# Down projection of an encoder block: gated features stationary, 512 output features moved at a time, the residual turned ahead of it

## The chip, the cores and the metric

The kernel runs on one core of a Trainium2 chip. The metric is the device time of one execution in microseconds (us); three executions of the kernel before are known, and the profile is of one more. Beside TensorE (PE) work VectorE (DVE), ScalarE (ACT), GpSimd (POOL) and SyncE (SP), whose queue issues the weight loads. Each has its own program and waits at semaphores.

## What is computed

One layer of an encoder block on 512 tokens with 1024 features, float32. The part around the change is the second half, the gated feed-forward with 2816 hidden features, which are 22 tiles of 128:

```
h = rms_norm(x, norm2_gain) * (1 + sc2) + sh2
a, b = split(h @ w_up)                  # 512 x 2816 each
a = dwconv3(a) + ffn_conv_b
y = (gelu(a) * b) @ w_down              # 2816 -> 1024
out = x + g2 * y                        # g2: one factor per output feature
```

Every float32 product is made of three products of a high and a low part: `w_hi*x_hi + w_hi*x_lo + w_lo*x_hi`.

## The kernel before

Activations lie with features in the partitions and the 512 tokens along the row: `xT` (the residual, 8 tiles of 128 x 512), `h_hi`/`h_lo`, and, after the gate, `g_hi`/`g_lo` (22 tiles). A matmul keeps a 128 x 128 piece of weights stationary and moves 512 tokens past it, so that a PSUM bank holds 128 output features in its rows and 512 tokens in its columns.

Weights come in pieces numbered n = 0 to 61: 24 of the mixer, 4 of its output projection, 22 of the up projection (`P_UP` = 28 on), 12 of the down projection (`P_DOWN` = 50 on). A piece is 256 output features (two units, u = 0, 1) by up to 8 tiles of 128 input features, and there are two slots for pieces. For each piece SP loads it into `w_raw` (L347) when POOL is done with the slot's last piece; ACT waits until TensorE is done with the piece two earlier and writes the rounded high parts, `high` (L546, two instructions); POOL writes the rests, `low` (L450, two instructions); and TensorE, in `pair`, waits for each unit's low part and issues three matmuls for each input tile.

The up projection's first two pieces (28 and 29) are written out by hand, each in two halves of 256 tokens (`up_half`), so that they can begin while the second half of the norm is still being made. Then a loop of ten turns on TensorE does pieces 30 to 49. ACT and DVE have a loop of eleven turns for the same. A turn of ACT's (L783) first copies two finished banks to `pad_f` (L787), which is what lets TensorE write those banks again (`a_free`); then it makes the high parts of the next turn's first piece; then squares and tanh for the GELU, each waiting for DVE; then the high parts of the second piece. DVE's turn makes the convolution, the GELU and the gate, and ends with the two tiles of `g_hi` and `g_lo` (L1556, L1557).

The down projection takes 256 output features at a time, in three pieces of 8, 8 and 6 input tiles, four times over. When a unit's 128 x 512 bank is done, DVE makes `bank * gate + xT` with the gate as one factor per partition (L1565), TensorE turns the result by four 128 x 128 transposes, which `turn_out` (L1131) issues between the matmuls of a later piece, ACT copies the turned bank to SBUF (L805) and issues its store (L809). For the last unit of all, that row of steps comes behind the last matmul.

Of the kernel before, what the change touches and what calls it, by code (L numbers as in the profile page):

```python
# [46 lines left out]
def encoder_block(nc, x, c, w_ada, b_ada, norm1_gain, w_in, conv_w, q_gain, k_gain, sink, w_o,  # L47
                  norm2_gain, w_up, ffn_conv_w, ffn_conv_b, w_down, out):
    fp32, f32r = mybir.dt.float32, mybir.dt.float32r
    ALU, ACT, AX = mybir.AluOpType, mybir.ActivationFunctionType, mybir.AxisListType  # L50
    MUL, ADD, SUB, MAX = ALU.mult, ALU.add, ALU.subtract, ALU.max

    P = 128
    S, D = x.shape[1], x.shape[2]
    KT = D // P
    NB = S // P
# [4 lines left out]
    FF = w_down.shape[1]  # L61
    FT = FF // P
    PC = 2 * P
# [16 lines left out]
    P_WO = P_MIX + NM * KV  # L80
    P_UP = P_WO + D // PC
    P_DOWN = P_UP + 2 * (FF // PC)
    CH = [8, 8, FT - 16]
    P_END = P_DOWN + len(CH) * (D // PC)


    PA_C, PA_B, PA_G1, PA_G2, PA_CW = 0, KT, 7 * KT, 8 * KT, 9 * KT
# [10 lines left out]
    wi, wo, wu, wd = k_rows(w_in), k_rows(w_o), k_rows(w_up), k_rows(w_down)  # L98
    out_v = out[0].rearrange("(b p) n -> p b n", p=P)

    ctx = ExitStack()
    with ctx:
# [3 lines left out]
        def sem(name):  # L106
            return ctx.enter_context(nc.semaphore(name))
# [3 lines left out]
        start = ExitStack()  # L111
# [27 lines left out]
        g_hi = sb("g_hi", [P, FT, S], f32r, into=channel)  # L139
        g_lo = sb("g_lo", [P, FT, S], f32r, into=channel)  # L140
# [6 lines left out]
        xT = sb("xT", [P, KT, S])  # L147
        w_raw = sb("w_raw", [P, 2, 8, PC])
        w_hi = sb("w_hi", [P, 2, 2, 8, P], f32r)
        w_lo = sb("w_lo", [P, 2, 2, 8, P], f32r)  # L150
        par = sb("par", [P, ROWS1 + ROWS2])
        mod = sb("mod", [P, 6 * KT])
        amp = sb("amp", [P, 2, KT])
        c_act = sb("c_act", [P, 2, KT])
        ident = sb("ident", [P, P])
        ones = sb("ones", [P, P])
# [4 lines left out]
        a_buf = sb("a_buf", [P, 2, S])  # L161
# [23 lines left out]
        ada_in = [sem(f"ada_in{k}") for k in range(2)]  # L185
        w_in_slot = [sem(f"w_loaded{s}") for s in range(2)]
        third_in = sem("third_loaded")
        out_dma = [sem(f"out_stored{s}") for s in range(2)]
        const_done = sem("const_done")
        dist_done = sem("dist_done")  # L190
        bias_done = sem("bias_done")
# [58 lines left out]
        def slot_of(n):  # L250

            return n % 2 if n < P_UP else 2 if n == P_UP else (n + 1) % 2

        def raw(n):
            return third_raw[:, :, :] if slot_of(n) == 2 else w_raw[:, slot_of(n), :, :]
# [75 lines left out]
            return 4 * g + 2 * "UB".index(kind) + u + 1  # L331
        STEPS_UP = 8

        block = ctx.enter_context(nc.Block())


        @block.sync
        def _(sp):
            def load(i, per, n, src):

                if n == P_UP:
                    sp.wait_ge(s_done, KV * NB * HG)
                    sp.dma_start(raw(n), src).then_inc(third_in, 16)
                    return
                if n >= 2:
                    sp.wait_ge(lo_ready, at(i, 2 * per, 2 * n - 2))
                sp.dma_start(raw(n)[:, 0:src.shape[1], :], src).then_inc(w_in_slot[slot_of(n)], 16)  # L347

            def parameters():

# [84 lines left out]
            with sp.Fori(1, 3) as i1:  # L435
                i = i1 - 1
                for n in range(6):
                    q, k0 = n // 3, 8 * (n % 3)
                    load(i, 6, P_DOWN + n, wd[:, k0:k0 + CH[n % 3], bass.ds(i1 * (2 * PC) + (q - 2) * PC, PC)])


        @block.gpsimd
# [89 lines left out]
        def _(act):  # L532
# [243 lines left out]
            for m in range(2 * KT):  # L776
# [3 lines left out]
                if m == 4:  # L780
                    root(None, 0, 3 + KV, 2, 1, 2)

            with act.Fori(0, FF // PC) as j:  # L783
                U = 2 * P_UP
                for u in range(2):
                    act.wait_ge(units_done, j * 4 + (U + u + 1))
                    act.activation(pad[u][:, 1:S + 1], bank[2 + u][:, :], ACT.Copy).then_inc(a_free, 1)  # L787
                high(j, 2, P_UP + 2)
                for u in range(2):
                    act.wait_ge(conv_done, j * 2 + (u + 1))  # L790
                    act.activation(b_buf[:, u, :], a_buf[:, u, :], ACT.Square).then_inc(f_sq, 1)
                for u in range(2):
                    act.wait_ge(z_done, j * 2 + (u + 1))
                    act.activation(b_buf[:, u, :], b_buf[:, u, :], ACT.Tanh,
                                   scale=GELU_C * GELU_S).then_inc(f_th, 1)
                high(j, 2, P_UP + 3)

            def store(q):

                stage = stages[q % 2]  # L800
                if q >= 2:
                    act.wait_ge(out_dma[q % 2], 32)
                for u in range(2):
                    act.wait_ge(yt_done, 2 * q + u + 1)
                    act.activation(stage[:, :, u * P:(u + 1) * P],  # L805
                                   bank[4 + 2 * (q % 2) + u][:, :].rearrange("p (b n) -> p b n", b=NB),
                                   ACT.Copy).then_inc(a_free, 1)
                    act.wait_ge(a_free, 2 + 2 * FF // PC + 2 * q + u + 1)
                    act.dma_start(out_v[:, :, q * PC + u * P:q * PC + (u + 1) * P],  # L809
                                  stage[:, :, u * P:(u + 1) * P]).then_inc(out_dma[q % 2], 16)  # L810

            stages = [b_buf[:, :, :].rearrange("p u s -> p (u s)").rearrange("p (b n) -> p b n", b=NB),
                      pad_f[:, 0:2 * S].rearrange("p (b n) -> p b n", b=NB)]
            for n in range(P_DOWN, P_END):
                if n + 2 < P_END:
                    high(None, 0, n + 2)
                if n == P_DOWN + 4:
                    store(0)
                if n == P_DOWN + 6:
                    store(1)  # L820
                if n == P_DOWN + 10:
                    store(2)
            store(3)
            for s in range(2):
                act.wait_ge(out_dma[s], 64)


        @block.tensor
        def _(pe):
# [208 lines left out]
            def pair(i, per, n, banks, rhs, kn=8, k_off=0, first=True, last=True, between=None):  # L1038

                for u in range(2):  # L1040
                    pe.wait_ge(lo_ready, at(i, 2 * per, 2 * n + u + 1))
                    for k in range(kn):
                        mm = tile_k(n, u, k, banks[u], rhs, k_off, first and k == 0, last and k == kn - 1)
                        if between and (u, k) == (1, 3):
                            between()
                    mm.then_inc(units_done, 1)
# [69 lines left out]
            for k in range(KT):  # L1116
                up_half(P_UP + 1, 4, 1, k)

            with pe.Fori(0, FF // PC - 1) as j:
                pe.wait_ge(a_free, j * 2 + 4)  # L1120
                pair(j, 2, P_UP + 2, (2, 3), h_parts)
                pe.wait_ge(b_free, j * 2 + 4)
                pair(j, 2, P_UP + 3, (4, 5), h_parts)

            def turn_out(i, q, u):

                pe.wait_ge(ffn_tiles, i * 4 + (FT + 2 * q + u + 1))

                pe.wait_ge(a_free, i * 4 + (2 + FT - 2 + 2 * q))
                for b in range(NB):  # L1130
                    mm = pe.transpose(bank[4 + 2 * q + u][:, b * P:(b + 1) * P],  # L1131
                                      (a_buf, y_buf)[q][:, u, b * P:(b + 1) * P], ident[:, :])
                mm.then_inc(yt_done, 1)

            for i in range(2):
                for q in range(2):
                    for cc in range(3):
                        if cc == 0:
                            pe.wait_ge(ffn_tiles, i * 4 + (FT - 2 + 2 * q))
                        if cc == 2:  # L1140
                            pe.wait_ge(ffn_tiles, FT)
                        between = None
                        if cc == 2:
                            def between(i=i, q=q):
                                turn_out(i, q, 0)
                        elif cc == 0 and i + q:
                            def between(i=i, q=q):
                                turn_out(*((i, 0) if q else (i - 1, 1)), 1)
                        pair(i, 6, P_DOWN + 3 * q + cc, (2 * q, 2 * q + 1), g_parts, kn=CH[cc], k_off=8 * cc,
                             first=cc == 0, last=cc == 2, between=between)  # L1150
            turn_out(1, 1, 1)


        @block.vector
        def _(dve):
# [401 lines left out]
                    dve.tensor_tensor(lo, y_buf[:, u, :], hi, SUB).then_inc(ffn_tiles, 1)  # L1557
                steps.leave(FF // PC)

            with dve.Fori(0, 2) as i:  # L1560
                for q in range(2):
                    for u in range(2):
                        f = 2 * q + u
                        dve.wait_ge(units_done, i * 12 + (2 * P_DOWN + 6 * q + 4 + u + 1))
                        dve.scalar_tensor_tensor((a_buf, y_buf)[q][:, u, :], bank[2 * q + u][:, :],  # L1565
                                                 mod[:, bass.ds(i * 4 + (5 * KT + f), 1)],
                                                 xT[:, bass.ds(i * 4 + f, 1), :].rearrange("p a n -> p (a n)"),
                                                 MUL, ADD).then_inc(ffn_tiles, 1)


def square_add(dve, f, sum_done, y_buf, b_buf, ADD):
# [32 lines left out]
```

## Time and profile before

| | |
|---|---|
| three executions | 805.38, 806.92, 809.6 us; median 806.92 |
| the profiled execution | 808.3 us by its own time, a span of 806.2 us in the trace, so 2.1 us lie around the span |
| mean granted TensorE clock | 0.995 of 2.4 GHz |
| busy in the span | PE 774.8, DVE 515.6, ACT 374.2, POOL 374.2 us |
| up projection's loop on TensorE | 460.18 to 677.81 us from the span's start |
| down projection on TensorE | 677.81 to 801.0 us, then 5.2 us to the span's end |

Busy time of TensorE overlaps, since matmuls are pipelined; what a matmul costs in a stream is the distance from its start to the next one's start, called its pitch below. The trace gives starts, durations, and for idle time what ended it.

### The profile page before, as it was taken

To read this page: it belongs to the slowest core of one execution; us is meant where nothing else is said; L and a number is where in the kernel's file an instruction comes from. 1 tells how busy PE (TensorE), PEld (TensorE's weight loads), DVE (VectorE), ACT (ScalarE), POOL (GpSimd) and SP (SyncE) were. 2 spreads that over 40 slices of the span, in tenths; PEclk is the share of its full clock that TensorE was granted. 3 is DMA by queue.
4 is the path that set the end of the run, shared out by engine and by line. 5 is a ranking of instruction groups with operands and counts; after the bars stand their busy time and mean duration, and the time that the engine had idled before them with its cause. 6 is when DMAs were issued, how large, how long until landed. Compare 5 with 4: busy or idle time off the path is not lost.

```text
span 806.2 us, 10380 instructions
## 1 busy us (share of the span) xinstructions
PE 774.8 (96%) x3709; PEld 644.4 (80%) x3709; DVE 515.6 (64%) x722; ACT 374.2 (46%) x664; POOL 374.2 (46%) x223
## 2 busy tenths in 40 slices
PE   3889999999999999999999999999999999999997
PEld 3677787788888888878889988888888888888886
DVE  5847876658765976686638799888888988000000
ACT  7665467455654575556524454434443343112220
POOL 2774423343453345244863255554444555444340
PEclk9999999999999999999999999999999999999999
DMA  8943342243414341533143042223333322323311
GB/s 301 381 146 116 134 155 78 72 164 131 158 54 181 131 157 52 184 130 108 57 150 105 4 154 85 75 100 104 104 104 104 98 75 76 104 92 118 131 52 40
DMA packets 83279, 96.03 MB, mean 119 GB/s; under 512 B 2674, under 2 KB 77610, under 8 KB 83242
## 3 DMA queue, kind: packets, MB, share of 16 engines
q1 hardware_dynamic: 79018, 93.44, 34.0%
q10 hardware_dynamic: 4224, 2.10, 0.8%
q8 instruction: 23, 0.38, 0.2%
q14 instruction: 14, 0.11, 0.0%
HBM read 93.43 MB, written 2.10 MB: 118 GB/s over the span
## 4 chain that ended last, share of the span: by engine, by line
PE 85%; DVE 9%; ACT 3%; issue 2%; DMA 1%; SPq 0%; DVEq 0%
PE bank L832 25%; PE bank L833 25%; PE bank L834 25%; PE bank L964 2%; PE bank L992 2%; PE bank L975 2%; DVE acc L1283 1%; DVE bank L1195 1%; DVE pt_lo L1347 1%; DMA ada<-in_w_ada_dram 1%; DVE a_buf L1371 1%; DVE sm L1333 1%; DVE prob L1326 1%; PE bank L881 1%; PE bank L880 1%
## 5 line engine op out<-in xcount | busy, mean ns | idle before, releaser
L832 PE MATMUL bank<-h_hi,w_hi 128*128 128x512 f32 (+1 forms) x760 | 294.8, 388 | 2.3 <-DVE q_st L1245 2.3
L833 PE MATMUL bank<-h_lo,w_hi 128*128 128x512 f32 (+1 forms) x760 | 292.4, 385 | 0.0
L834 PE MATMUL bank<-h_hi,w_lo 128*128 128x512 f32 (+1 forms) x760 | 292.2, 384 | 0.0
L450 POOL TENSOR_TENSOR w_lo<-w_raw,w_hi 128x1024 fp32r<-128x1024 f32 x76 | 194.8, 2585 | 195.4 <-ACT w_hi L546 188.1
L457 POOL TENSOR_TENSOR w_lo<-w_raw,w_hi 128x512 fp32r<-128x512 f32 x88 | 123.8, 1428 | 181.1 <-ACT w_hi L546 181.1
L546 ACT ACTIVATE w_hi<-w_raw 128x1024 fp32r<-128x1024 f32 x120 | 122.5, 1052 | 100.4 <-PE bank L834 100.4
L832 PEld LDWEIGHTS bank<-h_hi,w_hi 128*128 128x128 f32 x760 | 143.4, 189 | 30.0 <-issue 2.7
L834 PEld LDWEIGHTS bank<-h_hi,w_lo 128*128 128x128 f32 x760 | 143.6, 189 | 28.7
L833 PEld LDWEIGHTS bank<-h_lo,w_hi 128*128 128x128 f32 x760 | 143.7, 189 | 26.5
L832 PE MATMUL bank<-g_hi,w_hi 128*128 128x512 f32 x176 | 69.2, 393 | 0.0
L834 PE MATMUL bank<-g_hi,w_lo 128*128 128x512 f32 x176 | 68.6, 390 | 0.0
L833 PE MATMUL bank<-g_lo,w_hi 128*128 128x512 f32 x176 | 68.5, 389 | 0.0
L685 ACT ACTIVATE pt_hi<-bank 128x512 fp32r<-128x512 f32 x40 | 22.1, 593 | 59.4 <-PE bank L975 59.3
L1283 DVE SCALAR_TENSOR_TENSOR acc<-ada,c_act,acc 128x1024 f32<-128x1024 f32 x28 | 44.1, 1576 | 0.4
L787 ACT ACTIVATE pad_f<-bank 128x512 f32<-128x512 f32 x22 | 13.1, 599 | 66.1 <-PE bank L834 66.1
L1326 DVE SCALAR_TENSOR_TENSOR prob<-bank,sm,bias 128x256 f32<-128x256 f32 (+1 forms) x64 | 32.1, 542 | 17.5 <-PE bank L964 17.5
L671 ACT ACTIVATE prob<-prob,sm 128x256 f32<-128x256 f32 (+1 forms) x64 | 35.2, 555 | 14.1 <-DVE sm L1336 14.1
L1557 DVE TENSOR_TENSOR g_lo<-y_buf,g_hi 128x512 f32 x22 | 37.9, 1720 | 4.3 <-DVE g_hi L1556 3.0
L1565 DVE SCALAR_TENSOR_TENSOR y_buf<-bank,mod,xT 128x512 f32<-128x512 f32 x4 | 3.0, 751 | 58.7 <-PE bank L834 58.7
L834 PEld LDWEIGHTS bank<-g_hi,w_lo 128*128 128x128 f32 x176 | 33.0, 188 | 7.0
L1347 DVE TENSOR_TENSOR pt_lo<-bank,pt_hi 128x512 fp32r<-128x512 f32 x40 | 26.1, 685 | 19.5 <-ACT pt_hi L685 19.5
L832 PEld LDWEIGHTS bank<-g_hi,w_hi 128*128 128x128 f32 x176 | 33.1, 188 | 6.7
(186 smaller groups left out, 1056.9 us busy)
## 6 DMA issues: line engine op xcount, KB each, us to landing
w_raw<-in_w_in_dram SPq DMA_DIRECT2D x23, 1024.0 KB, 5.1
w_raw<-in_w_up_dram SPq DMA_DIRECT2D x21, 1024.0 KB, 4.9
ada<-in_w_ada_dram SPq DMA_DIRECT2D x32, 512.0 KB, 6.0
ada<-in_w_ada_dram SPq DMA_DIRECT2D x32, 256.0 KB, 6.3
w_raw<-in_w_down_dram SPq DMA_DIRECT2D x8, 1024.0 KB, 4.7
w_raw<-in_w_o_dram SPq DMA_DIRECT2D x4, 1024.0 KB, 4.9
w_raw<-in_w_down_dram SPq DMA_DIRECT2D x4, 768.0 KB, 4.2
x_nat<-in_x_dram SPq DMA_DIRECT2D x4, 512.0 KB, 5.2
```

Of the source, the lines that this page charges most:

```text
L450: pool.tensor_tensor(lo_of(n, u), raw(n)[:, :, u * P:(u + 1) * P], hi_of(n, u), SUB).then_inc(lo_ready, 1)
L457: ins = pool.tensor_tensor(lo_of(n, u)[:, k, :], raw(n)[:, k, u * P:(u + 1) * P], hi_of(n, u)[:, k, :], SUB)
L546: act.activation(hi_of(n, u), raw(n)[:, :, u * P:(u + 1) * P], ACT.Copy).then_inc(hi_ready, 1)
L671: act.activation(prob[:, b % 2, h, 0:w], prob[:, b % 2, h, 0:w], ACT.Exp, bias=sm[:, 1, b, h:h + 1], accum_out=sm[:, 3, b, h:h + 1]).then_ ...
L685: act.activation(pt_hi[:, t % 2, :], bank[TB[t % 2]][:, :], ACT.Copy).then_inc(pt_h, 1)
L832: pe.matmul(dst, w_h, rhs_hi, start=first, stop=False)
L833: pe.matmul(dst, w_h, rhs_lo, start=False, stop=False)
L834: return pe.matmul(dst, w_l, rhs_hi, start=False, stop=last)
L1283: dve.scalar_tensor_tensor(acc[:, :], ada[:, k % 2, :], c_act[:, 0, k:k + 1], acc[:, :], MUL, ADD).then_inc(ada_done, 1)
L1326: dve.scalar_tensor_tensor(prob[:, b % 2, h, 0:w], bank[SC[h % 2]][:, 0:w], sm[:, 6, b, h:h + 1], bias[:, h, c0:c0 + w], MUL, ADD).then_in ...
L1347: dve.tensor_tensor(pt_lo[:, t % 2, :], bank[TB[t % 2]][:, :], pt_hi[:, t % 2, :], SUB).then_inc(t_free, 1)
L1557: dve.tensor_tensor(lo, y_buf[:, u, :], hi, SUB).then_inc(ffn_tiles, 1)
```

## The change

The roles in the down projection are exchanged. The stationary operand is now 128 tokens of a gated feature tile, `g_hi[:, k, tokens]`, and 512 output features of `w_down` move past it, as two runs of 256 columns that lie 1024 elements apart in `w_hi` (the slot's two units). A bank then has 128 tokens in its rows and 512 output features in its columns, which is the layout of the output, so `turn_out` and its copies go. In exchange two things have to be put into that layout: the residual (`x2_rows_turn`: 16 transposes and, on ACT, four copies back over `xT`, once for each half F of the output features), and the gate, which is now a factor per column (DVE writes diagonals into `a_buf`, TensorE spreads them with a matrix of ones, ACT copies the banks to `pad_f`). DVE makes the output with two instructions for each bank, a product and a sum, and ACT issues the stores. A piece of weights is now 512 output features by 4 or 3 input tiles, still 12 pieces in the same slots.

```diff
-    CH = [8, 8, FT - 16]
-    P_END = P_DOWN + len(CH) * (D // PC)
+    CH = [4, 4, 4, 4, 3, 3]
+    K0 = [sum(CH[:n]) for n in range(len(CH))]
+    P_END = P_DOWN + 2 * len(CH)
...
+        DOWN_BANK = [(0, 1, 6, 7), (2, 3, 4, 5)]
...
+            def rows_out(F):
+                act.wait_ge(x2_turned, 4 * F + 4)
+                for b in range(NB):
+                    act.activation(xT[:, 4 * F + b, :], bank[DOWN_BANK[F][b]][:, :], ACT.Copy).then_inc(x2_rows, 1)
+
+            rows_out(0)
             with act.Fori(0, FF // PC) as j:
...
             for n in range(P_DOWN, P_END):
                 if n + 2 < P_END:
                     high(None, 0, n + 2)
-                if n == P_DOWN + 4:
+                if n == P_DOWN:
+                    act.wait_ge(conv_done, FT)
+                    for F in range(2):
+                        act.wait_ge(gate_done, F + 1)
+                        act.activation(pad_f[:, F * S:(F + 1) * S], bank[2 + F][:, :], ACT.Copy).then_inc(gate_copied, 1)
+                if n == P_DOWN + 1:
+                    rows_out(1)
+                if n == P_DOWN + 6:
                     store(0)
...
+            def x2_rows_turn(F):
+                for b in range(NB):
+                    for f in range(4):
+                        mm = pe.transpose(bank[DOWN_BANK[F][b]][:, place(f)],
+                                          xT[:, 4 * F + f, b * P:(b + 1) * P], ident[:, :])
+                    mm.then_inc(x2_turned, 1)
+
+            pe.wait_ge(t2_done, 2 * KT)
+            x2_rows_turn(0)
             with pe.Fori(0, FF // PC - 1) as j:
...
+            def down(F, cc):
+                n = P_DOWN + 6 * F + cc
+                pe.wait_ge(lo_ready, 2 * n + 2)
+                def cols(w, t):
+                    return w[:, slot_of(n), :, 2 * t:2 * t + 2, :].rearrange("p u c n -> p u (c n)")
                 for b in range(NB):
...
+                    tokens = slice(b * P, (b + 1) * P)
+                    for t in range(CH[cc]):
...
+                        pe.matmul(dst, g_hi[:, k, tokens], cols(w_hi, t), start=first, stop=False)
+                        pe.matmul(dst, g_hi[:, k, tokens], cols(w_lo, t), start=False, stop=False)
+                        mm = pe.matmul(dst, g_lo[:, k, tokens], cols(w_hi, t), start=False, stop=last)
...
+                    if (F, cc) == (0, 0):
+                        pe.wait_ge(a_free, 2 + FT)
+                        pe.wait_ge(gate_diag, 8)
+                        for h in range(2):
+                            pe.matmul(bank[2 + h][:, :], ones[:, :], a_buf[:, h, :], start=True,
+                                      stop=True).then_inc(gate_done, 1)
+                    if (F, cc) == (0, 1):
+                        pe.wait_ge(gate_copied, 2)
+                        pe.wait_ge(b_free, 2 + FT)
+                        x2_rows_turn(1)
...
+            for F in range(2):
+                for f in range(4):
+                    dve.tensor_scalar(a_buf[:, F, place(f)], ident[:, :], mod[:, 5 * KT + 4 * F + f:5 * KT + 4 * F + f + 1],
+                                      None, MUL).then_inc(gate_diag, 1)
...
+                    steps.link(dve.tensor_tensor(b_buf[:, b % 2, :], bank[DOWN_BANK[F][b]][:, :],
+                                                 pad_f[:, F * S:(F + 1) * S], MUL))
...
+                    dve.tensor_tensor(out4, y4, x4, ADD).then_inc(out_ready, 1)
```

Ahead of the loop of the up projection ACT's instructions stand like this in the kernel before (line, instruction, output and inputs, and what it waits for):

```order
L766 ACTIVATE h_hi<-b_buf,mod 128x256 x2
L783 UNCONDITIONAL_BRANCH
L783 ISA
L787 ACT_TABLE_LOAD
L787 ACTIVATE pad_f<-bank 128x512
L786 REGISTER_ALU
L787 ACTIVATE pad_f<-bank 128x512
L541 ISA
L546 ACTIVATE w_hi<-w_raw 128x1024 x2
```

and like this in the changed kernel:

```order
L780 ACTIVATE h_hi<-b_buf,mod 128x256 x2
L801 ACTIVATE xT<-bank 128x512 x4
L804 UNCONDITIONAL_BRANCH
L804 ISA
L808 ACT_TABLE_LOAD
L808 ACTIVATE pad_f<-bank 128x512
L807 REGISTER_ALU
L808 ACTIVATE pad_f<-bank 128x512
L555 ISA
L560 ACTIVATE w_hi<-w_raw 128x1024 x2
```

The four copies of the residual's rows stand ahead of the loop, so ahead of its table load, of the copies to `pad_f` and of the high parts of piece 30. At the same place TensorE's program was this (the last half-width matmul of piece 29, then the loop with piece 30):

```order
L834 MATMUL bank<-h_hi,w_lo 128x256
L1119 UNCONDITIONAL_BRANCH
L1119 ISA
L1041 ISA
L832 MATMUL bank<-h_hi,w_hi 128x512
```

The loop's first wide matmul followed at once. Now there stands:

```order
L847 MATMUL bank<-h_hi,w_lo 128x256
L1136 MATMUL bank<-ident,xT 128x128 x16
L1142 UNCONDITIONAL_BRANCH
L1142 ISA
L1054 ISA
L845 MATMUL bank<-h_hi,w_hi 128x512
```

All 16 transposes of the residual's first half come behind piece 29 and ahead of the loop. DVE's end was one instruction for each unit in a loop of two turns, and is now, behind the loop over the gated features, this (`b_buf` holds the product, `a_buf` and `y_buf` the output rows):

```order
L1598 TENSOR_SCALAR a_buf<-ident,mod 128x128 x8
L1610 TENSOR_TENSOR b_buf<-bank,pad_f 128x512
L1615 TENSOR_TENSOR a_buf<-b_buf,xT 128x2x2x128
L1610 TENSOR_TENSOR b_buf<-bank,pad_f 128x512
L1615 TENSOR_TENSOR a_buf<-b_buf,xT 128x2x2x128
```

The eight diagonals come first, and then a product and a sum for each bank, eight times in all.

## Rows read from the trace of the kernel before

**Rows 1.** The page: its first line.

```profile
span 806.2 us, 10380 instructions
```

**Rows 2.** Windows: start:end, length, busy us (instructions) by engine, PEclk, DMA.

```profile
460.18:677.81 217.63, 217.63 (x963) 180.19 (x961) 188.46 (x168) 89.51 (x113) 109.44 (x41) 1.00 0.30 99
677.81:801.00 123.19, 123.18 (x557) 101.66 (x555) 12.46 (x13) 25.93 (x29) 52.77 (x22) 1.00 0.26 85
```

**Rows 3.** Timeline of TensorE where its up loop begins: start, duration, instruction.

```profile
459.94 0.28 PE L833 MATMUL bank<-h_lo,w_hi 128*128 128x256 f32 x1
460.06 0.28 PE L834 MATMUL bank<-h_hi,w_lo 128*128 128x256 f32 x1
460.18 0.40 PE L832 MATMUL bank<-h_hi,w_hi 128*128 128x512 f32 x1
```

**Rows 4.** Timeline of ScalarE, the loop's first turn and the second's start.

```profile
449.62 1.28 ACT L787 ACT_TABLE_LOAD   x1
454.26 1.09 ACT L787 ACTIVATE pad_f<-bank 128x512 f32<-128x512 f32 x2 [3.36 <-PE bank L834]
...
467.65 1.28 ACT L787 ACT_TABLE_LOAD   x1
468.95 0.60 ACT L787 ACTIVATE pad_f<-bank 128x512 f32<-128x512 f32 x1
```

**Rows 5.** Timeline of GpSimd: the low parts of piece 30.

```profile
456.37 5.22 POOL L450 TENSOR_TENSOR w_lo<-w_raw,w_hi 128x1024 fp32r<-128x1024 f32 x2 [11.92 <-ACT w_hi L546]
```

**Rows 6.** Timeline of TensorE near the start: two batches of 16 transposes.

```profile
9.64 3.65 PE L845 MATMUL bank<-ident,x_nat 128*128 128x128 f32 x16 [7.13 <-DMA x_nat<-in_x_dram]
...
16.12 1.91 PE L845 MATMUL bank<-ident,x_nat 128*128 128x128 f32 x16
```

**Rows 7.** Windows of 1 us around TensorE's longest wait in mid-kernel.

```profile
59.00:60.00 1.00, 0.00 (x1) 0.03 (x1) 0.82 (x2) 0.98 (x2) 0.92 (x2) 1.00 1.08 383
...
61.00:62.00 1.00, 1.00 (x5) 0.76 (x4) 0.97 (x3) 1.00 (x3) 0.00 (x0) 0.66 0.15 42
62.00:63.00 1.00, 1.00 (x4) 0.81 (x3) 0.96 (x2) 0.25 (x1) 0.00 (x0) 0.50 0.00 0
...
64.00:65.00 1.00, 1.00 (x6) 0.89 (x5) 0.00 (x0) 0.29 (x1) 0.00 (x0) 0.63 0.02 8
```

**Rows 8.** Timeline of TensorE: keys and values, 128 tokens of `h_hi` stationary.

```profile
41.44 0.39 PE L880 MATMUL bank<-kv_hi,h_hi 128*128 128x512 f32 x1
41.66 0.39 PE L881 MATMUL bank<-kv_lo,h_hi 128*128 128x512 f32 x1
```

**Rows 9.** Timeline of TensorE: four transposes of `turn_out` between matmuls.

```profile
706.38 0.60 PE L1131 MATMUL bank<-ident,a_buf 128*128 128x128 f32 x4
...
707.05 0.39 PE L833 MATMUL bank<-g_lo,w_hi 128*128 128x512 f32 x1
```

**Rows 10.** Timeline of TensorE: a product with ones of 256 columns.

```profile
442.48 0.59 PE L1074 MATMUL bank<-y_buf,ones 128*128 128x256 f32 x2
...
443.03 0.28 PE L833 MATMUL bank<-h_lo,w_hi 128*128 128x256 f32 x1
```

**Rows 11.** Timeline of VectorE: two diagonals of the norm; its loop's last instruction.

```profile
432.69 0.48 DVE L1488 TENSOR_SCALAR y_buf<-ident,st 128x128 f32<-128x128 f32 x2
...
684.76 0.69 DVE L1557 TENSOR_TENSOR g_lo<-y_buf,g_hi 128x512 f32 x1
```

**Rows 12.** Timeline of ScalarE and GpSimd: a piece made ready in the down projection.

```profile
708.46 2.01 ACT L546 ACTIVATE w_hi<-w_raw 128x1024 fp32r<-128x1024 f32 x2 [6.62 <-PE bank L834]
...
709.60 4.74 POOL L450 TENSOR_TENSOR w_lo<-w_raw,w_hi 128x1024 fp32r<-128x1024 f32 x2 [3.87 <-ACT w_hi L546]
```

**Rows 13.** Timeline of VectorE and ScalarE's queue: a linked pair; the tail.

```profile
664.36 0.75 DVE L1537 SCALAR_TENSOR_TENSOR a_buf<-pad_f,par,a_buf 128x512 f32<-128x512 f32 x1 [0.15 <-DVE a_buf L1536]
...
801.24 0.75 DVE L1565 SCALAR_TENSOR_TENSOR y_buf<-bank,mod,xT 128x512 f32<-128x512 f32 x1 [3.80 <-PE bank L834]
...
803.37 0.38 ACTq L809 DMA_DIRECT2D out_dram<-pad_f  x1
```

More of the change, by code:

```diff
@@ L187, in encoder_block @@
         third_in = sem("third_loaded")
-        out_dma = [sem(f"out_stored{s}") for s in range(2)]
+        out_dma = sem("out_stored")
+        gate_diag, gate_done, gate_copied = sem("gate_diag"), sem("gate_spread"), sem("gate_copied")
+        x2_turned, x2_rows, down_done, out_ready = (sem("x2_turned"), sem("x2_rows"), sem("down_done"),
+                                                    sem("out_ready"))
         const_done = sem("const_done")
@@ L332, in encoder_block, with place, out_row @@
         STEPS_UP = 8
+        DOWN_BANK = [(0, 1, 6, 7), (2, 3, 4, 5)]
+        def place(f):
+            p = f % 2 * 2 + f // 2
+            return slice(p * P, (p + 1) * P)
+        def out_row(b):
+            return (a_buf, y_buf)[b // 2][:, b % 2, :]
         block = ctx.enter_context(nc.Block())
@@ L346, in load @@
                     sp.wait_ge(lo_ready, at(i, 2 * per, 2 * n - 2))
-                sp.dma_start(raw(n)[:, 0:src.shape[1], :], src).then_inc(w_in_slot[slot_of(n)], 16)
+                dst = raw(n) if n < P_DOWN else raw(n).rearrange("p (k c) n -> p k (c n)", c=2)
+                sp.dma_start(dst[:, 0:src.shape[1], :], src).then_inc(w_in_slot[slot_of(n)], 16)
             def parameters():
@@ L437, in _ @@
                 for n in range(6):
-                    q, k0 = n // 3, 8 * (n % 3)
-                    load(i, 6, P_DOWN + n, wd[:, k0:k0 + CH[n % 3], bass.ds(i1 * (2 * PC) + (q - 2) * PC, PC)])
+                    load(i, 6, P_DOWN + n, wd[:, K0[n]:K0[n] + CH[n], bass.ds(i1 * S - S, S)])
         @block.gpsimd
@@ L796, in _, with store @@
                 high(j, 2, P_UP + 3)
[L798 to L813, printed above, removed]
+            def store(F):
+                for b in range(NB):
+                    act.wait_ge(out_ready, 4 * F + b + 1)
+                    act.dma_start(out_v[:, b, F * S:(F + 1) * S], out_row(b)).then_inc(out_dma, 16)
             for n in range(P_DOWN, P_END):
@@ L816, in _ @@
                     high(None, 0, n + 2)
-                if n == P_DOWN + 4:
-                    store(0)
[L819 to L825, printed above, removed]
+                if n == P_DOWN:
[6 more added lines that the diff above has]
+                if n == P_DOWN + 6:
+                    store(0)
+            store(1)
+            act.wait_ge(out_dma, 16 * 2 * NB)
         @block.tensor
@@ L1117, in _ @@
                 up_half(P_UP + 1, 4, 1, k)
+            def x2_rows_turn(F):
+                for b in range(NB):
+                    for f in range(4):
[4 more added lines that the diff above has]
+            x2_rows_turn(0)
             with pe.Fori(0, FF // PC - 1) as j:
@@ L1123, in _ @@
                 pair(j, 2, P_UP + 3, (4, 5), h_parts)
-            def turn_out(i, q, u):
-                pe.wait_ge(ffn_tiles, i * 4 + (FT + 2 * q + u + 1))
-                pe.wait_ge(a_free, i * 4 + (2 + FT - 2 + 2 * q))
-                for b in range(NB):
[L1131 to L1150, printed above, removed]
@@ L1151, in _ @@
-            turn_out(1, 1, 1)
+            def down(F, cc):
[3 more added lines that the diff above has]
+                    return w[:, slot_of(n), :, 2 * t:2 * t + 2, :].rearrange("p u c n -> p u (c n)")
+                for b in range(NB):
+                    tokens = slice(b * P, (b + 1) * P)
+                    for t in range(CH[cc]):
+                        k = K0[cc] + t
+                        first, last = k == 0, k == FT - 1
+                        dst = bank[DOWN_BANK[F][b]][:, :].rearrange("p (u n) -> p u n", u=2)
+                        pe.matmul(dst, g_hi[:, k, tokens], cols(w_hi, t), start=first, stop=False)
+                        pe.matmul(dst, g_hi[:, k, tokens], cols(w_lo, t), start=False, stop=False)
+                        mm = pe.matmul(dst, g_lo[:, k, tokens], cols(w_hi, t), start=False, stop=last)
+                    if b == NB - 1:
+                        mm.then_inc(units_done, 2)
+                    elif last:
+                        mm.then_inc(down_done, 1)
@@ new lines, in _ @@
+            for F in range(2):
+                for cc in range(len(CH)):
+                    if F == 0 and cc == 0:
+                        pe.wait_ge(x2_rows, NB)
+                        pe.wait_ge(ffn_tiles, FT - 2)
+                    if F == 0 and cc == len(CH) - 1:
+                        pe.wait_ge(ffn_tiles, FT)
+                    if F == 1 and cc == 0:
+                        pe.wait_ge(x2_rows, 2 * NB)
+                    down(F, cc)
+                    if (F, cc) == (0, 0):
[8 more added lines that the diff above has]
+                        x2_rows_turn(1)
@@ L1558, in _ @@
                 steps.leave(FF // PC)
[L1560 to L1568, printed above, removed]
+            for F in range(2):
+                for f in range(4):
+                    dve.tensor_scalar(a_buf[:, F, place(f)], ident[:, :], mod[:, 5 * KT + 4 * F + f:5 * KT + 4 * F + f + 1],
+                                      None, MUL).then_inc(gate_diag, 1)
+            for F in range(2):
+                dve.wait_ge(gate_copied, F + 1)
+                dve.wait_ge(x2_rows, NB * (F + 1))
+                if F:
+                    dve.wait_ge(out_dma, 16 * NB)
+                for b in range(NB):
+                    if b < NB - 1:
+                        dve.wait_ge(down_done, (NB - 1) * F + b + 1)
+                    else:
+                        dve.wait_ge(units_done, 2 * (P_DOWN + 6 * F + 6))
+                    steps.link(dve.tensor_tensor(b_buf[:, b % 2, :], bank[DOWN_BANK[F][b]][:, :],
+                                                 pad_f[:, F * S:(F + 1) * S], MUL))
+                    out4, y4, x4 = (v.rearrange(r, u=2, c=2) for v, r in (
+                        (out_row(b), "p (c u n) -> p u c n"), (b_buf[:, b % 2, :], "p (u c n) -> p u c n"),
+                        (xT[:, 4 * F + b, :], "p (u c n) -> p u c n")))
+                    dve.tensor_tensor(out4, y4, x4, ADD).then_inc(out_ready, 1)
 def square_add(dve, f, sum_done, y_buf, b_buf, ADD):
```

## The prediction

> **What bounds the kernel now.** The span is 806.2 us [rows 1]; the profiled execution took 808.3 us by its own time, 0.2% above the median of the three runs, 806.92. I read the second half in windows first: TensorE is busy for 217.63 of 217.63 us in the up projection's loop and for 123.18 of 123.19 us in the down projection, while DVE, the next busiest, has 188.46 and 12.46 us [rows 2]. So both stages last as long as TensorE's stream of matmuls, and whatever the change adds to that stream, or puts in front of it, is paid in full. The loop is ten turns of two pieces of 48 matmuls, 960 in 217.63 us: a pitch of 0.2267 us (the row counts 963 because it takes in neighbours at its edges). Ten turns at that pitch leave no hidden waiting in the loop. Behind the last matmul of the down projection come 5.2 us of tail.
>
> Next I read, engine by engine, the place where the change puts work in front of the loop. Piece 29 ends in matmuls of 256 columns with a pitch of 0.12 us, and the loop's first wide matmul starts at 460.18 [rows 3]. To let it start, ACT had loaded its table at 449.62, in idle time, and copied the first banks to `pad_f` from 454.26 on, while TensorE was still in piece 29 [rows 4]; POOL made the low parts of piece 30 from 456.37 [rows 5], the first of the two by 456.37 + 5.22/2 = 458.98. So the loop began with 1.2 us to spare, and that is all the cover there is.
>
> **The change, part by part.**
>
> *Loop entry.* TensorE now does 16 transposes behind piece 29. A batch of 16 of this size, with the clock at its upper level, took 1.91 us [rows 6], so they end at 462.09. ACT is in order: the four copies of rows wait for all 16 (`x2_turned` 4) and stand ahead of the loop. Copies of 128 x 512 from PSUM take 0.60 us alone [rows 4] and 1.09 us for two, a step of 0.49, so four take 0.60 + 3 x 0.49 = 2.07 us, to about 464.18. The table load is inside the loop, behind them: 1.28 us and 0.02 to the next copy [rows 4], 465.48. Only then come the copies to `pad_f`, which before began at 454.26: ACT is 11.2 us late. Behind them on ACT wait the high parts of piece 30, for those POOL, and for POOL TensorE: the first low unit is there at 458.98 + 11.2 = 470.2 instead of 458.98. TensorE starts its loop at 470.2 instead of 460.18, **+10.0 us**, of which 1.9 are transposes and 8.1 idle. What is late next: DVE's first turn, by the same 11.2 us, and through it ACT's high parts of piece 31; TensorE is late by nearly as much, and its next wait keeps about the distance it had, so I take no second stall.
>
> The Trainium skill, page "ScalarE: Activation LUTs", section "What ACT_TABLE_LOAD costs", puts a drain of 1.38 us behind each load of 1.28. The trace disagrees: the copy at 468.95 starts 0.02 us behind the load's end. By the page the sum below would be 1.4 us more.
>
> *The clock behind the idle time.* TensorE's wait that ends at 60.00 is followed by windows with a granted clock of 0.66, 0.50, two of them, and 0.63 [rows 7], where the window from 63 to 64 reads as the one before it: the lower level, 1.2 GHz, at a loss of 0.34 + 0.50 + 0.50 + 0.37 = 1.7 us. Near the start, 16 transposes behind a wait of 7.13 us took 3.65 us against 1.91 later [rows 6], a loss of 1.74. An idle stretch of 8.1 us should cost as much: **+1.7 us**. From below nothing, if the level is kept; from above half of the time from 9.64 to 16.12, at which the second batch of transposes is at full pace, 3.2 us.
>
> The Trainium skill, page "TensorE: Matmul & The Clock Gate", section "Why this matters for your kernels", asks for no idle gaps between bursts of matmuls, since behind one the clock is at half. That rule speaks against this change, and the rows agree with it.
>
> *The matmuls.* 4 x 22 x 3 x 2 = 528 as before, each of 512 columns. With 128 tokens of a feature tile stationary the pitch was 0.22 to 0.23 us in the key and value projection [rows 8], the same as elsewhere. No matmul of the trace moves its columns in two runs. From above I price it as two matmuls of 256 columns, 2 x 0.12 = 0.24 us [rows 3], (0.240 - 0.2267) x 528 = +7.0 us; from below by 2.4 GHz and 512 columns, 0.2133 us, -7.1 us. I take **0**: it stays one instruction with 512 columns.
>
> *In the stream of the down projection.* Out go seven of the eight batches of four transposes: 706.38 to 707.05 holds one batch and one matmul, 0.67 - 0.23 = 0.44 us each [rows 9], -3.1. In come the second 16 transposes, 1.9 us, and two products with ones of 512 columns: one of 256 took 443.03 - 442.48 - 0.12 = 0.43 us [rows 10], so 0.86 each, +1.7. Together **+0.5 us**. Their waits should be covered. The diagonals: DVE leaves its loop at 685.45, 7.6 us into the down projection; eight diagonals at 0.28 us for the first and 0.20 for each further [rows 11], where two take 0.48, end at 9.3, and TensorE wants them behind its first piece, 48 x 0.2267 = 10.9 us in. The cover is 1.5 us; without it each microsecond counts in full. ACT's copies of the gate have all of the second piece, the second row copies all of F = 0.
>
> *Pieces.* Each needs both units ready at its start, where before the second had half a piece more. From the release at 708.46 to the end of both low parts at 714.34 are 5.9 us [rows 12]; the shortest piece, 3 input tiles, is 36 x 0.2267 = 8.2 us. Covered by 2.3. SP's loads keep their number and bytes.
>
> *Tail.* Before, DVE starts at 801.24 and the store is issued at 803.37, with four transposes and an ACT copy between [rows 13]. Now DVE does a product (0.75 at most), 0.15 us for the link [rows 13], and a sum, 0.69 [rows 11]: 1.6 us instead of 2.13, -0.5. The store has 128 rows of 2 KB instead of 512 of 512 bytes; from no gain to a few tenths: -0.1. **-0.6 us**. The bank before has its last matmul nine pitches earlier, 2.0 us, so DVE is free.
>
> Sum: +10.0 + 1.7 + 0.5 - 0.6 = **+11.6 us**, 808.3 to 819.9, a factor of 1.0144; on the median, **818.5 us**.
>
> **Rivals.**
> 1. *Two runs cost.* If each moving read pays for its second run as two matmuls of 256 do, +7.0: 825.5 us. For it: nothing in the trace has this shape. Against: each run is 256 contiguous columns.
> 2. *The diagonals come late.* If DVE reaches them 5 us later than reckoned, the wait of 3.5 us behind piece 50, with another 1.7 for the clock, gives 823.7. Against: DVE waits for ACT's copies in the loop's last turns, so it is in step with TensorE there.
> 3. *The matmuls get faster.* If the exchange of operands brings the pitch to 0.2133, -7.1: 811.4, still 0.55% slower. Against: tokens stationary had the same pitch in [rows 8].
> 4. *Not slower: the late entry is given back in the loop.* While TensorE idles, the loads and DVE could get ahead, and if the loop had waits of its own, the 8.1 us of idling and the 1.7 would be made up there: +1.8, 808.7. It decides if at least 7.6 of the 11.6 us come back. Against: 960 pitches fill the loop, so there is nothing to give back. The same holds if the change did not bring its copies in front of `pad_f`, but ACT's order shows that it does.
>
> **How the numbers follow.** A measurement of this kernel can tell about 0.5%, 4 us, from no change. The forecast has 0.73 (815 to 822: the clock from 0 to 3.2, the tail, the spread of the runs), the first rival 0.12, the second 0.04, the third 0.04, the fourth 0.05, and 0.02 stays for a gain that none of these gives. The range from 813.5 to 825.5 leaves out the third and fourth, and takes in the first with its bound. Faster 0.02, same 0.05, slower 0.93.
>
> **What would show it.** In the changed profile: 16 transposes from about 460.2; four copies on ACT, then a table load from about 464.2, `pad_f` at about 465.5; TensorE's first wide matmul at about 470.2, with a wait for POOL's low part ahead of it; a granted clock of 0.5 for some 3 us then; a pitch of 0.227 in the down projection; no wait ahead of the products with ones. I am wrong if that pitch is another, if the idle time is well off 8 us, or if waits for low parts appear at the starts of pieces.

## The result, and the profile after

The changed kernel took 818.88 us (median of four, 818.18 to 819.97) against 807.33 us for the kernel before beside it: a ratio of 1.0143, 95% interval 1.0118 to 1.0169, so slower by about 11.5 us. The profiled execution has a span of 817.2 us.

First the page: its first line and one group of its costliest instructions.

```profile
span 817.2 us, 10367 instructions
L845 PE MATMUL bank<-h_hi,w_hi 128*128 128x512 f32 (+1 forms) x760 | 295.6, 389 | 10.3 <-POOL w_lo L464 7.9
```

The loop's matmuls now have idle time ahead of them that GpSimd ended. The list of TensorE's waits from 430 us on says how often (in total, times, longest):

```profile
PE bank L845 <- POOL w_lo L464: 7.9, 1, 7.9
```

Of all of TensorE's waits in the second half this is the only new one: its first matmul in the loop of the up projection waits 7.9 us, once, for GpSimd's low part. The timelines of the engines at that place, TensorE, then ScalarE, then GpSimd, answer to [rows 3 to 5]:

```profile
459.67 1.91 PE L1136 MATMUL bank<-ident,xT 128*128 128x128 f32 x16
469.52 0.80 PE L845 MATMUL bank<-h_hi,w_hi 128*128 128x512 f32 x1 [7.94 <-POOL w_lo L464]
470.11 0.63 PE L846 MATMUL bank<-h_lo,w_hi 128*128 128x512 f32 x1
470.54 0.63 PE L847 MATMUL bank<-h_hi,w_lo 128*128 128x512 f32 x1
...
475.50 0.39 PE L847 MATMUL bank<-h_hi,w_lo 128*128 128x512 f32 x1
475.72 0.40 PE L845 MATMUL bank<-h_hi,w_hi 128*128 128x512 f32 x1
...
461.61 2.06 ACT L801 ACTIVATE xT<-bank 128x512 f32<-128x512 f32 x4 [12.53 <-PE bank L1136]
463.70 1.28 ACT L808 ACT_TABLE_LOAD   x1
464.99 1.09 ACT L808 ACTIVATE pad_f<-bank 128x512 f32<-128x512 f32 x2
...
467.10 5.14 POOL L464 TENSOR_TENSOR w_lo<-w_raw,w_hi 128x1024 fp32r<-128x1024 f32 x2 [23.17 <-ACT w_hi L560]
```

Read it from below. GpSimd's first low part is done at about 467.10 + 2.57 = 469.67 (half of the two), and TensorE starts with it, at 469.52; GpSimd waited for ScalarE's high part; ScalarE made it behind the copies to `pad_f`, these behind the table load, that behind the four copies of rows, and these began when the 16 transposes were done. (The 12.53 and 23.17 us in brackets count all the idle time of ScalarE and GpSimd since their last work, most of it from before the transposes.) The loop starts 9.85 us behind the place where it was due, the start of the transposes. Behind its start the pitch is 0.43 us, up to about 475.5. The windows of those microseconds say why (PEclk is the third number from the right):

```profile
464.00:465.00 1.00, 0.00 (x0) 0.00 (x0) 0.00 (x0) 0.99 (x2) 0.00 (x0) 1.00 0.00 0
465.00:466.00 1.00, 0.00 (x0) 0.00 (x0) 0.21 (x1) 1.00 (x3) 0.00 (x0) 0.52 0.00 0
...
474.00:475.00 1.00, 1.00 (x4) 0.81 (x3) 0.92 (x2) 0.65 (x2) 0.00 (x0) 0.50 1.04 367
```

TensorE stood idle from 461.6 on, the granted clock fell to the lower level (1.2 GHz) at 465, and the loop began at that level. The loop lasts 220.4 us instead of 217.63, 2.8 us more.

The two stages as windows, answering to [rows 2]:

```profile
469.50:689.90 220.40, 220.38 (x960) 182.23 (x961) 189.93 (x169) 90.16 (x114) 110.97 (x41) 0.99 0.29 98
689.93:813.30 123.37, 123.37 (x549) 101.40 (x547) 20.28 (x28) 25.00 (x28) 53.34 (x22) 1.00 0.24 85
```

The first is longer, the second about the same. In the timelines of TensorE and VectorE for the second stand the exchanged matmuls, the products with ones, the second batch of transposes, and the diagonals (each product with ones is recorded as two matmuls, so the two are x4):

```profile
690.16 0.39 PE L1161 MATMUL bank<-w_lo,g_hi 128*128 128x512 f32 x1
690.38 0.39 PE L1162 MATMUL bank<-w_hi,g_lo 128*128 128x512 f32 x1
...
700.81 1.88 PE L1182 MATMUL bank<-a_buf,ones 128*128 128x512 f32 x4
702.12 0.79 PE L1160 MATMUL bank<-w_hi,g_hi 128*128 128x512 f32 x1
702.76 0.39 PE L1161 MATMUL bank<-w_lo,g_hi 128*128 128x512 f32 x1
...
713.46 1.91 PE L1136 MATMUL bank<-ident,xT 128*128 128x128 f32 x16
715.12 0.48 PE L1160 MATMUL bank<-w_hi,g_hi 128*128 128x512 f32 x1
715.43 0.40 PE L1161 MATMUL bank<-w_lo,g_hi 128*128 128x512 f32 x1
...
697.49 1.66 DVE L1598 TENSOR_SCALAR a_buf<-ident,mod 128x128 f32<-128x128 f32 x8
```

The first 48 matmuls with tokens stationary go from 689.93 to 700.81: a pitch of 0.2267 us, as before to the last digit shown. No wait stands ahead of the products with ones, since the diagonals were ready at 699.15, 1.7 us early. And the timeline of the tail, answering to [rows 13]:

```profile
812.91 0.39 PE L1162 MATMUL bank<-w_hi,g_lo 128*128 128x512 f32 x1
813.34 0.69 DVE L1610 TENSOR_TENSOR b_buf<-bank,pad_f 128x512 f32<-128x512 f32 x1 [0.62 <-PE bank L1162]
814.06 0.69 DVE L1615 TENSOR_TENSOR y_buf<-b_buf,xT 128x512 f32<-128x512 f32 x1
```

DVE's two instructions follow the last matmul, and behind them comes the last store, whose group of the last two in the list of transfers (KB each, median us from issue to landing) is, first in the kernel before and then in the changed one:

```profile
out_dram<-pad_f ACTq DMA_DIRECT2D x2, 256.0 KB, 2.3
out_dram<-y_buf ACTq DMA_DIRECT2D x2, 256.0 KB, 2.0
```

From the start of the last matmul to the span's end are 4.3 us, where the kernel before had 5.6 (800.59 to 806.2). DVE's two instructions are done 1.41 us behind its start, and the last store lands 2.0 us behind its issue instead of 2.3.

So the difference of the two executions is made up like this, all from starts in the two traces: entry +9.85, loop +2.78, down projection +0.20 (from its first matmul to its last), tail -1.32. That is +11.5. The spans differ by 11.0 because the stretch ahead of 460 us, which the change doesn't touch, was 0.5 us shorter in this trace.

### The profile page after: what moved, and what is told of

Read it like the earlier page. It is cut to its first block, busy times and chain, and to the rows that moved or that the text cites. A ratio compares the mean times of both kernels' runs of the same rounds, so it can differ in the third digit from the quotient of the medians.

```text
span 817.2 us, 10367 instructions
## 1 busy us (share of the span) xinstructions
PE 779.8 (95%) x3713; PEld 648.3 (79%) x3713; DVE 523.9 (64%) x738; ACT 374.8 (46%) x666; POOL 375.0 (46%) x223
## 4 chain that ended last, share of the span: by engine, by line
PE 82%; DVE 9%; issue 5%; ACT 3%; DMA 1%; POOL 0%; SPq 0%; DVEq 0%; POOLq 0%
PE bank L845 19%; PE bank L846 19%; PE bank L847 19%; PE bank L1162 5%; PE bank L1160 5%; PE bank L1161 5%; PE bank L977 2%; PE bank L1005 2%; PE bank L988 2%; DVE acc L1319 1%; DVE pt_lo L1383 1%; DMA ada<-in_w_ada_dram 1%; PE bank L894 1%; DVE a_buf L1407 1%; PE bank L893 1%
## 5 line engine op out<-in xcount | busy, mean ns | idle before, releaser
L1610 DVE TENSOR_TENSOR b_buf<-bank,pad_f 128x512 f32<-128x512 f32 x8 | 5.5, 689 | 102.5 <-PE bank L1162 102.5
L1160 PE MATMUL bank<-w_hi,g_hi 128*128 128x512 f32 x176 | 69.0, 392 | 0.0
L1162 PE MATMUL bank<-w_hi,g_lo 128*128 128x512 f32 x176 | 68.5, 389 | 0.0
L1161 PE MATMUL bank<-w_lo,g_hi 128*128 128x512 f32 x176 | 68.5, 389 | 0.0
L1575 DVE SCALAR_TENSOR_TENSOR a_buf<-pad_f,par,a_buf 128x512 f32<-128x512 f32 x22 | 37.6, 1707 | 3.3 <-DVE a_buf L1573 1.7
L1161 PEld LDWEIGHTS bank<-w_lo,g_hi 128*128 128x128 f32 x176 | 33.0, 188 | 7.1 <-issue 0.2
L1160 PEld LDWEIGHTS bank<-w_hi,g_hi 128*128 128x128 f32 x176 | 33.0, 188 | 7.0 <-issue 0.2
```

The lines of the kernel that those rows point to most:

```text
L1160: pe.matmul(dst, g_hi[:, k, tokens], cols(w_hi, t), start=first, stop=False)
L1161: pe.matmul(dst, g_hi[:, k, tokens], cols(w_lo, t), start=False, stop=False)
L1162: mm = pe.matmul(dst, g_lo[:, k, tokens], cols(w_hi, t), start=False, stop=last)
L1575: dve.scalar_tensor_tensor(a_buf[:, u, :], pad[u][:, 2:S + 2], w(PA_FW + 2 * FT), a_buf[:, u, :], MUL, ADD).then_inc(conv_done, 1)
```

## The experiments

Theory E: the loss is the late entry into the loop, made of the chain on ScalarE (copies, table load) and of the clock behind the idle time. Its rivals: M, that the exchanged operands or the turns in the down projection cost it, and T, that the transposes themselves hold the loop up.

**ScalarE's copies one turn later.** TensorE's transposes stay where they are. The loop's body becomes the function `turns`, so that the copies can stand between its first turn and the other ten (parts left out are marked by three dots, here and below).

```diff
-            rows_out(0)
-            with act.Fori(0, FF // PC) as j:
+            def turns(j):
...
+            with act.Fori(0, 1) as j:
+                turns(j)
+            rows_out(0)
+            with act.Fori(1, FF // PC) as j:
+                turns(j)
```

> The changed kernel with ScalarE's four copies of the first half's rows moved behind the first turn of its loop (the first turn is written as a loop of one turn, the rest as a loop of ten); TensorE's 16 transposes stay ahead of its loop. Theory E (the loss is the late entry: 7.9 us idle because those copies and the table load stand ahead of the copies to pad_f, and 2.8 us for the clock behind the idle time): TensorE starts its loop at once behind the transposes, so 818.9 - 7.9 - 2.8 = about 808.2 us, a ratio to the kernel before of 1.000 to 1.003. Theory M (the loss is in the exchanged operands and the second turn, the entry is only where the wait shows): no more than 2 us less, about 817 to 819 us. Theory T (the transposes themselves hold the loop up): about 817.

Measured 807.54 us, ratio to the kernel before 1.001 (0.9989 to 1.0032). TensorE's timeline:

```profile
461.44 1.91 PE L1141 MATMUL bank<-ident,xT 128*128 128x128 f32 x16
463.10 0.47 PE L850 MATMUL bank<-h_hi,w_hi 128*128 128x512 f32 x1
463.41 0.39 PE L851 MATMUL bank<-h_lo,w_hi 128*128 128x512 f32 x1
...
680.83 0.39 PE L1165 MATMUL bank<-w_hi,g_hi 128*128 128x512 f32 x1
```

The loop follows the transposes at once, 1.66 us behind their start, at the upper level, and lasts 217.7 us, up to the down projection's first matmul at 680.83. By the trace that leaves +1.7 us at the entry, +0.1 in the loop, +0.2 in the down projection and -1.3 in the tail, together +0.6 us, which the measurement can't tell from nothing. M and T, by which about 817 us were due, fall: the exchange, the transposes and the products are all in place, and what remains is at most 0.3%.

**TensorE kept busy through the wait.** The loop still starts late.

```diff
             x2_rows_turn(0)
+            pe.wait_ge(x2_rows, 1)
+            for r in range(32):
+                pe.matmul(bank[0][:, :], h_hi[:, 0, 0:P], h_hi[:, 0, :], start=True, stop=True)
```

> The changed kernel with 32 extra matmuls of 512 columns on TensorE during the idle time, into a bank whose copy is done; their results are overwritten later. Theory E with the clock as a term of its own: the loop still starts at about 469.5 to 470, but the granted clock stays at 1.00 there, so 2.8 us less than the changed kernel, about 816.1. If the slow pitch at the loop's start (0.43 us) has another cause than the idle time (weights or tokens that arrive slowly), the time stays at about 819.

Measured 816.11 us, ratio 1.0098 (1.0066 to 1.013). TensorE's timeline:

```profile
463.38 7.57 PE L1144 MATMUL bank<-h_hi 128*128 128x512 f32 x32 [0.69 <-ACT xT L801]
470.79 0.41 PE L845 MATMUL bank<-h_hi,w_hi 128*128 128x512 f32 x1
471.04 0.40 PE L846 MATMUL bank<-h_lo,w_hi 128*128 128x512 f32 x1
...
688.43 0.39 PE L1163 MATMUL bank<-w_hi,g_hi 128*128 128x512 f32 x1
```

The extra matmuls fill the wait. A window of 1 us at the loop's start:

```profile
470.00:471.00 1.00, 1.00 (x6) 0.74 (x5) 1.00 (x1) 0.00 (x0) 1.00 (x2) 1.00 0.00 0
```

The loop starts 10.0 us behind the transposes' start, as late as in the changed kernel, but at a granted clock of 1.00, and lasts 217.6 us, up to 688.43. So the 2.8 us are the clock's, and work without use bought them back.

**The entry work alone, in the kernel before.** The copies go to a region that is written again before it is read; the down projection is the old one.

```diff
+            act.wait_ge(x2_turned, NB)
+            for b in range(NB):
+                act.activation(g_lo[:, FT - 4 + b, :], bank[(0, 1, 6, 7)[b]][:, :], ACT.Copy).then_inc(x2_rows, 1)
             with act.Fori(0, FF // PC) as j:
...
+            pe.wait_ge(t2_done, 2 * KT)
+            for b in range(NB):
+                for f in range(4):
+                    mm = pe.transpose(bank[(0, 1, 6, 7)[b]][:, f * P:(f + 1) * P],
+                                      xT[:, f, b * P:(b + 1) * P], ident[:, :])
+                mm.then_inc(x2_turned, 1)
             with pe.Fori(0, FF // PC - 1) as j:
```

> The kernel before with the entry work alone added: the same 16 transposes of the residual ahead of TensorE's loop and the same four copies ahead of ScalarE's, into a region that nothing reads; the down projection stays the old one. Theory E: all of the loss and a bit more, since the shorter tail isn't there: 807.3 + 9.8 + 2.8 = about 819.9 us, ratio 1.0155. Theory M: 807.3 plus 1.9 for the transposes, about 809.

Measured 820.05 us, ratio 1.0162 (1.0125 to 1.0199). TensorE's timeline:

```profile
457.81 1.91 PE L1126 MATMUL bank<-ident,xT 128*128 128x128 f32 x16
467.65 0.79 PE L836 MATMUL bank<-h_hi,w_hi 128*128 128x512 f32 x1 [7.94 <-POOL w_lo L451]
```

The loop starts 9.84 us late, as in the changed kernel, with the same wait for the same low part, and lasts 220.2 us. The entry alone makes the whole loss. By the trace it is 9.84 + 2.6 = 12.4 us, more than the changed kernel's 11.5, since the tail stays long here; the two measured ratios are too close to tell that apart.

**The table loaded ahead.** One tanh of one element in ScalarE's idle time; then no load stands in the loop.

```diff
+            act.activation(st[:, 5, 14:15], ones[:, 0:1], ACT.Tanh)
             rows_out(0)
```

> The changed kernel with one tanh of one element ahead of the four copies, in ScalarE's idle time, so that the table of tanh is loaded there and no load stands in the loop. Theory E, as summed term by term: the loop starts 1.3 us earlier (the load of 1.28 us leaves the chain), idle time 6.6 instead of 7.9 us, the clock's loss the same: about 817.6 us. If the copies to pad_f were not held up by the load, nothing moves: 818.9.

Measured 816.72 us, ratio 1.0113 (1.0077 to 1.0148). The timelines of ScalarE and TensorE:

```profile
461.97 2.06 ACT L801 ACTIVATE xT<-bank 128x512 f32<-128x512 f32 x4 [11.02 <-PE bank L1137]
463.89 1.12 ACT L809 ACTIVATE pad_f<-bank 128x512 f32<-128x512 f32 x2
...
468.44 0.79 PE L846 MATMUL bank<-h_hi,w_hi 128*128 128x512 f32 x1 [6.51 <-POOL w_lo L464]
```

The copies to `pad_f` follow the copies of rows without a gap, and TensorE's wait is 6.51 us instead of 7.94: 1.4 us on ScalarE's chain are 1.4 us on TensorE. The loop lasts 219.4 us, so it lost 1.8 us to the clock here, not the 2.8 that I expected to stay.

**Both halves turned in the down projection.** Nothing is left ahead of the loop. The first half is turned behind the second piece, the second half behind the third, both into banks 2 to 5.

```diff
-            rows_out(0)
...
-            pe.wait_ge(t2_done, 2 * KT)
-            x2_rows_turn(0)
...
                         pe.wait_ge(b_free, 2 + FT)
-                        x2_rows_turn(1)
+                        x2_rows_turn(0)
+                    if (F, cc) == (0, 2):
+                        pe.wait_ge(x2_rows, NB)
+                        x2_rows_turn(1)
```

> The changed kernel with nothing ahead of the up projection's loop: both halves of the residual are turned in the down projection, behind its second and third pieces, into the banks 2 to 5, and copied by ScalarE there. Theory E: the loop starts as in the kernel before; of the change stay the down projection with 1.7 us more of transposes (0.2 + 1.7) and the tail shorter by 1.3 us: 807.3 + 0.6 = about 807.9 us, ratio 0.998 to 1.003. Theory M (the exchanged operands cost something that the entry only covers up): 810 us or more.

Measured 808.5 us, ratio 1.0004 (0.9982 to 1.0026). By its trace the entry is +0, the loop 217.6 us, the down projection +2.0 and the tail -1.3: +0.7 us, which this measurement can't tell from nothing. The exchange as such is neutral here.

**The same, and TensorE kept busy through an older wait.** Nine extra matmuls ahead of the mixer's first product, where a clock at half was seen in [rows 7].

```diff
+            for r in range(9):
+                pe.matmul(bank[OB][:, :], h_hi[:, 0, 0:P], h_hi[:, 0, :], start=True, stop=True)
```

> As the kernel with both halves turned later, and nine extra matmuls on TensorE, into a bank that is free, in its wait of 2.3 us ahead of the mixer's first product; their results are overwritten later. If keeping TensorE busy through a wait keeps the clock, as it did at the loop's entry, the windows behind that wait show 1.00 and the 1.7 us lost there come back: 1.7 us less than that kernel, about 806.2, ratio to the kernel before 0.996 to 1.001. If the clock falls there for another reason, no change.

Measured 808.47 us, ratio 0.9998 (0.9975 to 1.002). One window behind that wait, first of the kernel without the extra matmuls:

```profile
64.00:65.00 1.00, 1.00 (x4) 0.75 (x3) 0.97 (x2) 1.00 (x5) 0.00 (x0) 0.50 0.57 194
```

and then with them:

```profile
64.00:65.00 1.00, 1.00 (x8) 0.87 (x7) 0.64 (x2) 0.29 (x2) 0.00 (x0) 1.00 0.00 0
```

The clock is kept at that place in this trace, but that the extra matmuls kept it is not shown: in the trace of the kernel before with the entry work, which has none there, TensorE waits 2.32 us at that place too, and the granted clock is 1.00 in every window from 62 to 65 us. The median did not move, and its interval of about 2 us to either side could only just have shown the 1.7 us expected. Whether anything is gained stays open; no version that I ran is measurably faster than the kernel before.

## Why the prediction was right

It said 818.5 us with a loss at the loop's entry; 818.88 was measured. By its terms:

- **Loop entry, +10.0.** Measured +9.85, with 7.94 us idle against 8.1. The chain is the one that was worked out: four copies 2.06 us (2.07), the load 1.28, the copies to `pad_f` 5.32 us behind the start of the transposes (5.3). Shown by moving the copies (0 idle), by taking the load out of the chain (1.4 us less) and by the entry alone (all of it).
- **No second stall, nothing given back.** Right: no other new wait in the list, and the loop without the clock's loss lasts 217.6 to 217.7 us. The fourth rival falls with it.
- **The clock, +1.7.** Right in kind, too small: +2.8, inside the bound of 3.2. I took the loss from a wait of 2 us and from one of 7 us near the start, but here the first 13 matmuls ran at 0.43 us. The second of these sources was misread, as told below the list. In the three traces with the idle time the loss was 2.8, 2.6 and 1.8 us, so no one size is right.
- **The matmuls, 0.** Right: 0.2267 us, two runs or one, where the first rival needed 0.240 and the third 0.2133. Both fall by the trace itself.
- **The stream of the down projection, +0.5.** Measured +0.2. The products with ones took 702.76 - 700.81 - 0.23 = 1.72 us (1.7), the second transposes 715.43 - 713.46 - 0.23 = 1.74 (1.9): behind the last of a batch the next matmul starts before the batch's 1.91 us are over.
- **Covers.** The diagonals had 1.7 us to spare (1.5), the pieces showed no wait. The second rival did not come.
- **The tail, -0.6.** Too small: -1.32. DVE's two instructions took 1.41 us instead of 1.6, since both are 0.69 with a step of 0.72; DVE began 0.43 us behind the last matmul's start instead of 0.65; and the store landed 0.3 us sooner. That the longer rows make the store faster is not shown: the eight stores before landed in 2.3 to 2.4 us, the eight after in 2.0 to 2.7.

The misread source of the clock's term is [rows 6]. While the batch behind the wait of 7.13 us took its 3.65 us, the granted clock of the kernel before was 1.00 in each window of 1 us from 9 to 14 us. One of them:

```profile
10.00:11.00 1.00, 1.00 (x7) 1.00 (x6) 0.02 (x1) 0.91 (x3) 0.00 (x0) 1.00 1.09 380
```

So it is not shown that those 1.74 us are the clock's, and what slowed that batch stays open. Their agreement with the 1.7 of [rows 7] was no support, and the bound of 3.2, worked out from the same rows, held by luck.

The clock's and the tail's errors, +1.1 and -0.7, nearly cancel, so it is partly luck that the sum is better than its parts. The mechanism, the late entry and the lower clock behind it, is the one that was put down.

The page "ScalarE: Activation LUTs" of the Trainium skill, section "What ACT_TABLE_LOAD costs", has a drain of 1.38 us behind a load. The changed kernel's trace disagrees too: the load ends at 464.98 and the copy starts at 464.99.

## What to carry to other kernels

Before you put a step ahead of a loop, ask which engine takes it in order and what stands behind it there: here 2 us of copies that nobody needed for 200 us kept back the copies that free a bank and the weights of the next piece, and the engine that bounds the kernel paid for the whole chain. A copy that is needed late belongs behind the first turn, or where its engine waits anyway; with that one call moved, the trace shows 0.6 us left of the loss. Count a long wait of TensorE with the lower clock behind it: here 6.5 to 7.9 us of idling cost 1.8 to 2.8 us more.

## What the runs showed of the hardware that I had not expected

The clock doesn't fall at the same waits in every execution. The profile of the kernel before shows 0.50 in the windows from 62 and from 99 us, that of the changed kernel in those from 25, 63 and 466 us, with the same program up to 460 us. In the traces of the two kernels and of the first five experiments, which share that program on TensorE, the place where the loop is due lies between 457.8 and 461.4 us. It goes with the number of such stretches ahead of it: with none (the kernel before with the entry work) it is 457.8, with two (the kernels before and after, the table loaded ahead) 459.7 to 460.2, with three (the other three) 460.8 to 461.4. So part of the spread of the runs comes from here, and a comparison of one stretch in two traces is better than one of two spans.

An extra instruction can remove a repeated one: with the tanh's table loaded ahead of the loop, one load of 1.28 us stands ahead of the loop and none in it, where before there was one in each of eleven turns.
